# A streaming encoder's layer norms in a new order, with the last third's mean subtracted by GpSimd

## What was changed

On VectorE the reciprocal of the first third goes ahead of the weight splits, which are now taken one at a time (`between(0)`, `between(1)`), and the centring of the last third is gone. ScalarE copies the last third's mean from PSUM to SBUF, and GpSimd subtracts the copy. On TensorE the second third's `hand_out` goes behind the first unit of `entry` (in the final norm it stays where it was). Where the last third is modulated, the 32 sample tokens are no longer instructions of their own for each tile: VectorE multiplies and adds them for four tiles at once, and ScalarE copies VectorE's result for them.

```diff
--- before.py
+++ after.py
@@ -318,7 +318,7 @@
     def __init__(self, m, layer, part, rs, split=None, final=False, ahead=()):
         self.m, self.rs, self.hT, self.split, self.final, self.ahead = m, rs, m.hT, split, final, ahead
         tag = f"{layer}{part}"
-        names = ("folded", "centred", "squared", "summed", "root", "inv", "spread", "normed", "h", "hi",
+        names = ("folded", "own", "copied", "centred_last", "centred", "squared", "summed", "root", "inv", "spread", "normed", "h", "hi",
                  "low", "y_act", "y_dve", "stored")
         self.S = {n: m.sem(f"ln{tag}_{n}") for n in names}
         if not final:
@@ -344,6 +344,10 @@
     def placed(self):
 
         return self.rs[:, NTOK * self.PART:NTOK * self.PART + NT]
+
+    def last_mean(self):
+
+        return self.rs[:, NTOK * self.PART + NT:NTOK * self.PART + 2 * NT]
 
     def spread_inverse(self, t):
 
@@ -369,9 +373,9 @@
         nc.tensor.matmul(self.spread_inverse(t), m.ones[:], self.placed(), start=True, stop=True).then_inc(S["spread"], 1)
 
     def tensor(self, pe):
-        for t in range(2):
-            self.total(pe, t)
-            self.hand_out(pe, t)
+        self.total(pe, 0)
+        self.hand_out(pe, 0)
+        self.total(pe, 1)
 
     def gpsimd(self, pool, between=None):
         m, S, nc = self.m, self.S, self.m.nc
@@ -392,6 +396,10 @@
                 nc.gpsimd.tensor_copy(high, tile).then_inc(split_done, 1)
         if between:
             between()
+        pool.wait_ge(S["copied"], 1)
+        for ks in self.HALVES:
+            x = m.xT[:, ks, self.cols[2]]
+            nc.gpsimd.tensor_tensor(x, x, spread(self.last_mean(), HALF), ALU.subtract).then_inc(S["centred_last"], 1)
 
     def sync(self, sp):
         m, S, cols = self.m, self.S, self.cols
@@ -412,7 +420,10 @@
 
         def square(t, half):
             ks = self.HALVES[half]
-            act.wait_ge(S["centred"], 2 * t + half + 1)
+            if t < 2:
+                act.wait_ge(S["centred"], 2 * t + half + 1)
+            else:
+                act.wait_ge(S["centred_last"], half + 1)
             nc.scalar.activation(self.hT[:, ks, cols[t]], m.xT[:, ks, cols[t]], ACT.Square).then_inc(S["squared"], 1)
 
         def root(t):
@@ -422,11 +433,14 @@
         def modulated(t, half, to, done):
             act.wait_ge(S["normed"], 2 * t + half + 1)
             ks = self.HALVES[half]
+            last = t == NTOK - 1
+            at = slice(t * NT, TP if last else (t + 1) * NT)
             for k in range(ks.start, ks.stop):
-                for s, c0, cn in segments(t):
-                    at = slice(t * NT + c0, t * NT + c0 + cn)
-                    ins = nc.scalar.activation(to[:, k, at], m.xT[:, k, at], ACT.Identity,
-                                               bias=self.shift[:, k, s:s + 1], scale=self.scale[:, k, s:s + 1])
+                ins = nc.scalar.activation(to[:, k, at], m.xT[:, k, at], ACT.Identity,
+                                           bias=self.shift[:, k, 0:1], scale=self.scale[:, k, 0:1])
+            if last:
+                act.wait_ge(S["h"], 2 * t + half + 1)
+                ins = nc.scalar.activation(to[:, ks, TP:N], self.hT[:, ks, TP:N], ACT.Copy)
             ins.then_inc(S[done], 1)
 
         def result(t):
@@ -438,6 +452,7 @@
 
         act.wait_ge(S["folded"], 1)
         nc.scalar.activation(self.rs[:, N - 1:N], m.eps[:], ACT.Sqrt)
+        nc.scalar.activation(self.last_mean(), self.mean(2), ACT.Copy).then_inc(S["copied"], 1)
         square(0, 0)
         square(0, 1)
         square(1, 0)
@@ -482,7 +497,10 @@
                                     m.groups[:].unsqueeze(2).broadcast_to(by_group), ALU.mult).then_inc(S["inv"], 1)
 
         def normed(t):
-            dve.wait_ge(S["centred"], 2 * t + 2)
+            if t < 2:
+                dve.wait_ge(S["centred"], 2 * t + 2)
+            else:
+                dve.wait_ge(S["centred_last"], 2)
             dve.wait_ge(S["squared"], 2 * t + 2)
             dve.wait_ge(S["spread"], t + 1)
             for ks in self.HALVES:
@@ -493,11 +511,19 @@
 
             dve.wait_ge(S["normed"], 2 * t + half + 1)
             ks = self.HALVES[half]
+            last = t == NTOK - 1
+            at = slice(t * NT, TP if last else (t + 1) * NT)
+            if last:
+                by_tile = [P, HALF, TS]
+                own = [x[:, ks, 1:2].broadcast_to(by_tile) for x in (self.scale, self.shift)]
+                h = self.hT[:, ks, TP:N]
+                nc.vector.tensor_tensor(h, m.xT[:, ks, TP:N], own[0], ALU.mult).then_inc(S["own"], 1)
             for k in range(ks.start, ks.stop):
-                for s, c0, cn in segments(t):
-                    at = slice(t * NT + c0, t * NT + c0 + cn)
-                    ins = nc.vector.tensor_scalar(self.hT[:, k, at], m.xT[:, k, at], self.scale[:, k, s:s + 1],
-                                                  self.shift[:, k, s:s + 1], ALU.mult, ALU.add)
+                ins = nc.vector.tensor_scalar(self.hT[:, k, at], m.xT[:, k, at], self.scale[:, k, 0:1],
+                                              self.shift[:, k, 0:1], ALU.mult, ALU.add)
+            if last:
+                dve.wait_ge(S["own"], half + 1)
+                ins = nc.vector.tensor_tensor(h, h, own[1], ALU.add)
             ins.then_inc(S["h"], 1)
 
         def low(t, half):
@@ -516,26 +542,25 @@
 
         centre(0)
         centre(1)
+        inverse(0)
+        dve.wait_ge(S["folded"], self.folds)
         if between:
-            between()
-        dve.wait_ge(S["folded"], self.folds)
-        inverse(0)
+            between(0)
         normed(0)
         if self.final:
             result(0)
-            centre(2)
             for t in (1, 2):
                 inverse(t)
                 normed(t)
                 result(t)
             return
-        modulate(0, 0)
-        modulate(0, 1)
-        low(0, 0)
-        low(0, 1)
+        for half in range(2):
+            modulate(0, half)
+            low(0, half)
         inverse(1)
+        if between:
+            between(1)
         normed(1)
-        centre(2)
         for half in range(2):
             modulate(1, half)
             low(1, half)
@@ -555,6 +580,7 @@
             @block.tensor
             def _(pe):
                 norm.tensor(pe)
+                norm.hand_out(pe, 1)
                 norm.total(pe, 2)
                 norm.hand_out(pe, 2)
 
@@ -780,6 +806,8 @@
                         ks = range(HALF * half, HALF * half + HALF)
                         mm = product(bank, b, hh, hl, slice(t * NT, (t + 1) * NT), range(KT), ks, KT)
                     mm.then_inc(S["u_ready"], 1)
+                    if unit == 0:
+                        norm.hand_out(pe, 1)
                     if unit == 1:
                         norm.total(pe, 2)
                     if unit == 2:
@@ -868,12 +896,7 @@
                     .then_inc(S["w_lo"], 1)
 
             items = list(plan.walk())
-            def first_tiles():
-
-                for b in range(2):
-                    split_lo("up", 1, b, b)
-
-            norm.vector(dve, first_tiles)
+            norm.vector(dve, lambda b: split_lo("up", 1, b, b))
             for at_item, (kind, j, n, f, tiles, downs) in enumerate(items):
                 count = n if kind == "up" else KT // 2
                 nxt = items[at_item + 1] if at_item + 1 < len(items) else None
@@ -2565,6 +2588,8 @@
                                 mm = nc.tensor.matmul(ps[:, n % OWN_BANKS, 0:NT], w[:, i, k], x[:, k, t * NT:(t + 1) * NT],
                                                       start=k == q == 0, stop=k == KT - 1 and q == 2)
                         mm.then_inc(S["ready"], 1)
+                        if n == 0:
+                            norm.hand_out(pe, 1)
                         if n == 1:
                             norm.total(pe, 2)
                         if n == 2:
@@ -2866,7 +2891,7 @@
                     chain.link(nc.vector.tensor_scalar(find.level[:, signed].bitcast(F32), find.low[:], -1.0, None, ALU.mult))
 
                 chain.issue(nc.vector.memset(find.count[:], 0.0))
-                norm.vector(dve, lambda: (low(0), low(1)))
+                norm.vector(dve, low)
                 for i in range(2, SEARCH_TILES):
                     low(i)
                 dve.wait_ge(S["wi_moved"], 2)
```

## The computation

```python
def layer_norm(x, g, b):
    xf = x.astype(F32)
    mu = jnp.mean(xf, -1, keepdims=True)
    var = jnp.mean(jnp.square(xf - mu), -1, keepdims=True)
    return ((xf - mu) * lax.rsqrt(var + LN_EPS) * g.astype(F32) + b.astype(F32)).astype(x.dtype)

def trunk(x, c, past, W):
    ...
        x = layer_norm(DN_ALPHA * x + g_m * out, W['ln_mix_g'][l], W['ln_mix_b'][l])
        h = x * (1 + sc_f) + sh_f
        prev = jnp.zeros((B, CONV_W - 1, 2 * D_FF), x.dtype) if past is None else past['ffn_conv'][l]
        out, cs = conv_ffn(h, prev, W['ffn_w_in'][l], W['ffn_conv_w'][l], W['ffn_conv_b'][l], W['ffn_w_out'][l])
        convs.append(cs)
        x = layer_norm(DN_ALPHA * x + g_f * out, W['ln_ffn_g'][l], W['ln_ffn_b'][l])
```

## The kernel as it stood

| | us | share of the span |
|---|---|---|
| profiled execution, its own time | 3033.12 | |
| its span | 3031.3 | |
| TensorE (PE) busy | 2849.1 | 94% |
| VectorE (DVE) busy | 1510.1 | 50% |
| ScalarE (ACT) busy | 901.9 | 30% |
| GpSimd (POOL) busy | 424.4 | 14% |

### Profiler output for the unedited kernel

How to read it: one execution, slowest core, us unless ns; L and a number is a source line. 1 busy time by engine, 2 the same in 40 slices (tenths; PEclk the granted TensorE clock), 3 DMA queues, 4 the chain that set the end, 5 groups by cost and what they waited for, 6 DMA issues and landing times. The chain is left out here.

```text
span 3031.3 us, 46088 instructions
## 1 busy us (share of the span) xinstructions
PE 2849.1 (94%) x17625; PEld 2539.2 (84%) x17625; DVE 1510.1 (50%) x2672; ACT 901.9 (30%) x1814; POOL 424.4 (14%) x682
## 2 busy tenths in 40 slices
PE   7999999989899999999979999997979999999995
PEld 3556657768799999999969588677979999999995
DVE  1022466644654354453562888654465435445355
ACT  1112344320521120121222678764052112012122
POOL 0000000001011111111100034661011111111110
PEclk8998889979899999999989999999989999999998
DMA  8440000010111111111112046102011111111111
GB/s 335 133 167 1 22 8 1 1 39 32 36 48 42 49 45 46 49 38 54 37 33 103 25 169 181 34 8 93 32 39 49 37 54 44 46 49 38 54 37 64
DMA packets 53507, 179.55 MB, mean 59 GB/s; under 512 B 7272, under 2 KB 16040, under 8 KB 48328
## 3 DMA queue, kind: packets, MB, share of 16 engines
q1 hardware_dynamic: 51008, 173.85, 17.3%
q10 hardware_dynamic: 2344, 3.61, 0.6%
HBM read 163.31 MB, written 13.51 MB: 58 GB/s over the span
## 5 line engine op out<-in xcount | busy, mean ns | idle before, releaser
L751 PE MATMUL ps<-t_hh,t_wh 128*128 128x352 f32 x2112 | 686.3, 325 | 8.1 <-DVE t_hl L507 8.0
L751 PE MATMUL ps<-t_hl,t_wh 128*128 128x352 f32 x2112 | 679.7, 322 | 0.0
L751 PE MATMUL ps<-t_hh,t_wlo 128*128 128x352 f32 x2112 | 679.3, 322 | 0.0
L867 DVE TENSOR_TENSOR t_wlo<-t_wraw,t_wh 128x1024 fp32r<-128x1024 f32 (+2 forms) x152 | 164.7, 1084 | 736.5 <-POOL t_wh L728 735.3
L751 PEld LDWEIGHTS ps<-t_hh,t_wh 128*128 128x128 f32 x2112 | 398.5, 189 | 11.1 <-DVE t_hl L507 10.1
L751 PEld LDWEIGHTS ps<-t_hl,t_wh 128*128 128x128 f32 x2112 | 399.1, 189 | 0.7 <-issue 0.5
L751 PEld LDWEIGHTS ps<-t_hh,t_wlo 128*128 128x128 f32 x2112 | 398.1, 189 | 0.0
L842 ACT ACTIVATE t_u<-ps 128x320 f32<-128x320 f32 (+1 forms) x352 | 122.9, 389 | 911.4 <-PE ps L751 853.6
L751 PE MATMUL ps<-t_sh,t_wh 128*128 128x352 f32 x1056 | 341.3, 323 | 2.2 <-DVE t_xT L942 1.7
L751 PE MATMUL ps<-t_sl,t_wh 128*128 128x352 f32 x1056 | 340.8, 323 | 0.0
L751 PE MATMUL ps<-t_sh,t_wlo 128*128 128x352 f32 x1056 | 340.7, 323 | 0.0
(11 more groups left out here) (351 smaller groups left out, 4619.2 us busy)
## 6 DMA issues: line engine op xcount, KB each, us to landing
t_wraw<-in_wfi SPq DMA_DIRECT2D x88, 512.0 KB, 3.7
t_wada<-in_wada SPq DMA_DIRECT2D x32, 1024.0 KB, 6.4
t_bdsa<-in_wada SPq DMA_DIRECT2D x32, 512.0 KB, 6.2
t_wraw<-in_wfo SPq DMA_DIRECT2D x32, 384.0 KB, 3.1
t_wraw<-in_wfo SPq DMA_DIRECT2D x32, 320.0 KB, 2.9
t_bdsa<-in_wo SPq DMA_DIRECT2D x15, 512.0 KB, 8.3
t_xT<-in_xT SPq DMA_DIRECT2D x1, 4224.0 KB, 19.8
x_scratch<-t_xT SPq DMA_DIRECT2D x1, 4224.0 KB, 12.4
```

The lines of the kernel that those rows point to most:

```text
L751: mm = nc.tensor.matmul(ps[:, bank, 0:NT], w[:, b, k], x[:, slots[k], cols], start=k == n == 0, stop=k == total - 1 and n == 2)
L867: nc.vector.tensor_tensor(wlo[:, b, 0:k], raw[:, b, 0:k], wh[:, b, 0:k].bitcast(F32), ALU.subtract) \
```

## On the chip

Run time stayed within half a per cent, up by 0.47%.

The changed kernel takes 3047.35 us (median of 7 runs, 3038.62 to 3048.48) against 3031.75 us (median of 7) for the kernel before, run beside it. The ratio is 1.0047, 95% interval 1.0037 to 1.0056: slower by about 14 us, where 10 us less had been forecast.

The account below looks back on a forecast made before the run. VectorE's order was taken to set when TensorE's entry units may start in the FFN norms. Gains of 2 x 3 us there, 3.5 in the odd norm and 0.9 in the last sum to 10.4, giving 3021.5 us, range 3015 to 3027.

Parts of the forecast that it names:

- GpSimd's subtraction: In the last norm: about 3.3 us a half, scaled from 2404 ns for 1024 columns, ending long before its squares are wanted.
- its way to lose: All four norms: GpSimd's traffic slows VectorE's scaling and modulation, TensorE's wait keeps its clock low; about 3037 us, chance 0.04.
- The reciprocal of the first third goes ahead of two weight splits: First FFN norm, VectorE: the reciprocal no longer waits behind two splits, 3.4 us for everything behind it.
- TensorE starts the first two units of the entry earlier: FFN norms: two units done by about 775.5, then a wait for ScalarE's squares, costing speed in the next unit.
- a gain of 3 us for each FFN norm: Norms ahead of the FFNs: 3 us less each, as not all of VectorE's earlier work reaches the end.
- The odd layer's norm: The sum of squares leads straight to index weights and TensorE stays busy from there: 3.5 us less.
- In the last norm the centring leaves the chain: Final norm: 3.06 us of centring leave, but the reciprocal then waits for ScalarE until about 3006.2; 0.9 us less.
- The last third's centring, 3.15 us, leaves VectorE: FFN norms, between scaling and modulating the second third: its low halves come about 6 us earlier, not all reaching the end.

## Afterwards

### Why the prediction was wrong

The forecast was 10.4 us less, 3021.5 us (3031.75 less 10.4 is 3021.35), in a range of 3015 to 3027; the kernel took 3047.35 us, 1.0047 (1.0037 to 1.0056) times the kernel before.

**The main cause: GpSimd's subtraction holds VectorE up, which the forecast put at nothing.** The forecast counted for the subtraction only that it ends before its squares are wanted. It does: some 3.3 us a half was forecast, 3.43 was the mean, and the subtraction ended at 2212.89 in the second FFN norm where its squares began at 2233.74. What was missed is what VectorE does in that time. In that norm the placing of the inverse (the multiplication that lays the reciprocal out for the spreading) took 2.60 us in place of 0.53 and the weight split 4.18 in place of 1.23, and both stand in the path to the scaling of the first third. With the mean put back on VectorE, all else kept, the ratio fell from 1.0047 to 1.0014, and the same stretches of the trace were 11.2 us shorter. With GpSimd's subtraction alone added to the kernel before, the ratio was 1.0065 (1.0048 to 1.0082), more than the whole change lost.

A second cause is nearly as large: the new place of the second third's spreading, told below. With that alone undone the ratio fell from 1.0047 to 1.0021 (1.0010 to 1.0032), an interval that overlaps the 1.0003 to 1.0025 of the run with the mean back on VectorE, so which of the two costs more in the changed kernel is not shown. With both undone the ratio was 0.9976, some 7 us less than before, so the gains that the forecast added up were there in the main, 7 us of its 10.4.

The forecast did name GpSimd's traffic, with a low clock behind TensorE's new wait, as its way to lose. GpSimd did hold VectorE and the clock did fall, and the loss was larger than its 3037 us; but slower had a chance of 0.04 only, and the instructions in mind were the wrong ones. The scaling, which takes one input from PSUM, ran undisturbed at 3.14 us, and the modulation was held in one norm, for 3 us. The two held in most norms were the placing and the split, which were held in the old order too.

The SBUF page of the Trainium skill ("SBUF — State Buffer", section "Who interferes with whom") says that a VectorE instruction with two SBUF inputs and a GpSimd instruction that reads SBUF exclude each other, for a whole instruction and not by sharing bandwidth. The traces agree: the split ended 1.07 us behind the end of GpSimd's second subtraction (2213.96 and 2212.89), about its own 1.23 us; with the subtraction cut into pieces of 0.94 us the split fell from 4.18 to 1.95 us. The ratio of that kernel was 1.0029 (1.0011 to 1.0048), which is not clear of the changed kernel's.

**The reciprocal of the first third goes ahead of two weight splits: "3.4 us for everything behind it."** The step was right as to VectorE, though the 3.4 us were read in the first norm alone, and was given back. With the mean on VectorE and the spreading ahead, the scaling of the first third came 3.4, 3.6 and 2.0 us earlier than before in the three norms, counted from the first centring; with GpSimd subtracting it came 0.6 and 3.4 us earlier and 2.4 later.

**TensorE starts the first two units of the entry earlier, "and then waits" for the last third's squares.** The wait was foreseen and mis-sized. It was counted as a small loss inside a gain of 3 us for each FFN norm. TensorE waited 3.98 us and then went on partly at 1.2 GHz (a granted clock of 0.83 and 0.79 over the next two stretches of 10 us, against 1.00 with the spreading ahead; both with the mean on VectorE), and the second spreading, put behind the first unit, came late for VectorE, 1.6 us in the second FFN norm. Putting the spreading back ahead of the first unit gained 9.3 us over the norms with the mean on VectorE (ratio 1.0014 to 0.9976) and 7.1 us with it on GpSimd (1.0047 to 1.0021). How the cost divides between the late spreading and the clock was not tried. The first units had no need to start early: the last third's sum hangs on ScalarE, which modulates the second third and then squares, so an early start moved TensorE's idle time to a place behind which its clock was lower.

**The odd layer's norm, forecast to gain 3.5 us because TensorE stays busy from the last third's sum of squares on.** It lost most, 6.7 us. The sum did not come earlier, 37.94 us from the first centring to the end of the root against 36.89, and TensorE, idle for 3.93 us just before, did the work behind it at a lower clock: a granted clock of 0.50 over the 10 us that begin with the index weights, against 0.66 in the kernel before. With the spreading ahead again, GpSimd still subtracting, it was 0.83, and of the 6.7 us 0.6 were left.

**In the last norm the centring leaves the chain: "0.9 us."** The mechanism was right: the centring left the chain and ScalarE's root ended the wait. The 0.9 us were lost in the same norm to the placing of the first inverse, 1.43 us in place of 0.54 beside GpSimd's subtraction, and its stretch was 41.25 us against 41.16.

**The last third's centring, 3.15 us, leaves VectorE.** The forecast rightly let little of this reach the end, since ScalarE's modulation and squares set when the last third's sum can begin. With the spreading ahead in both, the second FFN norm took 15.6 us from the scaling of the second third to that of the last with the centring on VectorE, and 15.2 with it on GpSimd. So the move to GpSimd had almost nothing to gain.

### What to carry to other kernels

Before giving work to an idle GpSimd, read what VectorE does in that time: here instructions of VectorE that take both inputs from SBUF, and one modulation, waited for the end of GpSimd's instruction, up to 3 us, while those with an input in PSUM ran on. And take work off an engine only where the trace shows that this work ends the wait: here the centring stood beside ScalarE's longer chain. An earlier start for TensorE was worth nothing where the next thing it needed came no earlier, and the work behind the gap ran at a lower clock.

### What the runs showed of the hardware

- GpSimd's casts hold VectorE in the same way: the odd norm's split took 2.06 us in the changed kernel and with the mean back on VectorE, and ended 1.07 us behind the end of the cast (1558.88 and 1557.81).
- The reciprocal, with one input, took 0.70 us while GpSimd subtracted; a modulation, with one tensor input too, was held for 3 us (3.38 us in place of 0.45) in the odd norm. What sets the two apart was not tried.
- The hold goes both ways. Of GpSimd's subtractions of 1408 columns the shortest took 3.16 us, and the one beside the first FFN norm's weight split took 4.14. Of those of 352 columns, 0.93 us by themselves, the one beside a split took 1.91.
